# Reordering the ScalarE weight copies and moving one weight sum from GpSimd to VectorE in a seven-product ConvFFN

**Profile.** One profiled execution on the slowest core, in us unless ns is written; L12 is line 12 of the kernel. 1 busy time (PEld: TensorE's weight loads), 2 busy tenths in 40 slices (PEclk: granted clock), 3 DMA queues, 4 the chain that ended last, 5 costly groups with the idle time before them and its releaser, 6 DMA issues.

```text
span 1216.1 us, 21634 instructions
## 1 busy us (share of the span) xinstructions
PE 1186.7 (98%) x8636; PEld 1156.6 (95%) x8636; DVE 734.8 (60%) x1468; ACT 514.8 (42%) x881; POOL 615.8 (51%) x628
## 2 busy tenths in 40 slices
PE   7999999999999999999999999999999999999996
PEld 7887899999999999999999999999999999999996
DVE  5999556567845688455512754355785557855542
ACT  6333455444334454343522533344443444533354
POOL 4643435347954469542454323434588355874430
PEclk9999999999999999999999999999999999999998
DMA  6311134221342203422422222322223221232212
GB/s 239 111 36 26 44 81 135 91 69 35 105 139 70 83 22 105 140 74 66 124 85 87 69 80 70 121 71 70 69 71 139 70 83 56 70 139 82 67 40 78
DMA packets 33652, 103.74 MB, mean 85 GB/s; under 512 B 4880, under 2 KB 6928, under 8 KB 33552
## 3 DMA queue, kind: packets, MB, share of 16 engines
q1 hardware_dynamic: 29344, 98.40, 24.8%
q10 hardware_dynamic: 4224, 4.22, 1.1%
HBM read 98.29 MB, written 4.79 MB: 85 GB/s over the span
## 4 chain that ended last, share of the span: by engine, by line
PE 80%; DVE 9%; ACT 4%; POOL 4%; issue 2%; DMA 1%; ACTq 0%; SPq 0%; DVEq 0%
PE psum L398 62%; PE psum L593 12%; PE psum L494 3%; POOL w_lo L1259 2%; DVE psum L1749 2%; DVE psum L1637 2%; DVE block_lo L1637 2%; ACT psum L1022 1%; ACT w_hi L950 1%; DVE squares_sum L1848 1%; PE psum L438 1%; PE psum L673 1%; PE psum L446 0%; POOL arena L1274 0%; POOL w_raw L1285 0%
## 5 line engine op out<-in xcount | busy, mean ns | idle before, releaser
L398 PE MATMUL psum<-x_hi,w_hi 128*128 128x288 f32 x1856 | 401.8, 298 | 6.8 <-ACT w_hi L741 6.8
L398 PE MATMUL psum<-x_hi,w_lo 128*128 128x288 f32 x1856 | 398.5, 296 | 1.1 <-POOL w_lo L1179 1.1
L398 PE MATMUL psum<-x_lo,w_hi 128*128 128x288 f32 x1856 | 398.3, 296 | 0.0
L1179 POOL TENSOR_TENSOR w_lo<-w_raw,w_hi 128x1024 fp32r<-128x1024 f32 (+2 forms) x104 | 231.0, 2226 | 277.5 <-ACT w_hi L741 277.4
L398 PEld LDWEIGHTS psum<-x_hi,w_hi 128*128 128x128 f32 x1856 | 299.9, 189 | 9.0 <-ACT w_hi L741 6.8
L398 PEld LDWEIGHTS psum<-x_hi,w_lo 128*128 128x128 f32 x1856 | 299.9, 189 | 1.5 <-POOL w_lo L1179 1.5
L398 PEld LDWEIGHTS psum<-x_lo,w_hi 128*128 128x128 f32 x1856 | 300.0, 189 | 0.0
L1749 DVE SCALAR_TENSOR_TENSOR psum<-arena,params,psum 128x608 f32<-128x608 f32 x176 | 150.6, 855 | 88.5 <-ACT psum L1022 84.2
L1179 POOL TENSOR_TENSOR w_lo<-arena,w_hi 128x1024 fp32r<-128x1024 f32 (+1 forms) x52 | 120.2, 2311 | 131.7 <-ACT w_hi L741 131.7
L593 PE MATMUL psum<-block_hi,w_hi 128*128 128x288 f32 x448 | 132.7, 296 | 7.0 <-POOL w_lo L1259 7.0
L741 ACT ACTIVATE w_hi<-w_raw 128x1024 fp32r<-128x1024 f32 (+2 forms) x104 | 100.3, 969 | 88.5 <-PE psum L398 78.5
(11 more groups left out here) (184 smaller groups left out, 1502.3 us busy)
## 6 DMA issues: line engine op xcount, KB each, us to landing
w_raw<-in_w_up SPq DMA_DIRECT2D x44, 512.0 KB, 3.3
arena<-in_w_up SPq DMA_DIRECT2D x44, 512.0 KB, 3.3
w_raw<-in_w_down SPq DMA_DIRECT2D x16, 512.0 KB, 3.6
arena<-in_w_down SPq DMA_DIRECT2D x16, 512.0 KB, 3.7
w_raw<-in_w_in_c SPq DMA_DIRECT2D x16, 512.0 KB, 3.2
w_raw<-in_w_in_ab SPq DMA_DIRECT2D x12, 512.0 KB, 3.7
w_raw<-in_w_out_ab SPq DMA_DIRECT2D x16, 256.0 KB, 2.6
w_raw<-in_w_out_c SPq DMA_DIRECT2D x8, 512.0 KB, 3.3
```

The source lines that it names most:

```text
L398: last = nc.tensor.matmul(PS[:, 2 * (q % 2 if slot is None else slot) + half, 0:HALF], w[q][:, k * P:(k + 1) * P], r[:, r_at, half * HALF: ...
L1179: nc.gpsimd.tensor_tensor(w_lo[slot][:, 0:nk * P], raws[RAW_SLOT[RAW[u]]][:, 0:nk * P], w_hi[slot][:, 0:nk * P].bitcast(F32), ALU.subtract ...
```

**Old kernel.**

- median of 3 runs: 1217.85 us (1217.67 to 1220.06)
- the profiled execution, its own time: 1217.85 us
- its span: 1216.1 us
- TensorE matmuls busy: 1186.7 us (98%)
- VectorE, ScalarE, GpSimd busy: 734.8, 514.8, 615.8 us (60%, 42%, 51%)
- mean granted TensorE clock, share of full speed: 0.996
- TensorE's waits at the block products (L593), by the trace for GpSimd's splits (L1259): 7.0 us in 4 waits, the longest 1.8

**Computes.**

```python
h = rmsnorm(x, p["ffn_norm"][layer])
up = h @ p["w_up"][layer]                       # 1024 -> 2 x 2816
c, fb = causal_dwconv(up, ffn_bufs[layer], p["ffn_conv_w"][layer], p["ffn_conv_b"][layer])   # 3 taps
x = x + (jax.nn.silu(c[..., :D_FF]) * c[..., D_FF:]) @ p["w_down"][layer]   # 2816 -> 1024
```

**Patch.** On ScalarE the copies of weight blocks 5 to 7 (`block_hi`) are put behind `blocks_hi` of the last hidden tile and its `second_copy`, instead of ahead of them. The sum of pair 1, kind 6, goes from GpSimd (behind the split of block 7) to VectorE (behind `take_p5(1)`, ahead of `take_p2(0)`). The semaphore counts follow: five sums a stage on GpSimd, eleven on VectorE.

```diff
-    POOL_SUMS = [(0, 5), (1, 5), (0, 6), (0, 3), (0, 7), (1, 6)]
-    VECTOR_SUMS = [(p, k) for p, ks in ((1, (3, 7)), (2, (5, 6, 3, 7)), (3, (5, 6, 3, 7))) for k in ks]
+    POOL_SUMS = [(0, 5), (1, 5), (0, 6), (0, 3), (0, 7)]
+    VECTOR_SUMS = [(p, k) for p, ks in ((1, (6, 3, 7)), (2, (5, 6, 3, 7)), (3, (5, 6, 3, 7))) for k in ks]
...
@@ ScalarE, ffn @@
                     if FAST[g]:
                         copy_p1(ud, 0)
-                        for m in range(5, 8):
-                            block_hi(layer, g, m)
 
                         def second_copy():
                             act.wait_ge(tap_ready, (nt + c0) * 2)
                             copy_p1(ud, 1)
                         blocks_hi(nt - 1, second_copy)
+                        for m in range(5, 8):
+                            block_hi(layer, g, m)
                         for m in range(8, MS):
...
@@ GpSimd, block_sum @@
                 elif kind == 6:
                     pool.wait_ge(raw_ready[RAW_SLOT[r]], RAW_COUNT[r] * 16)
-                    pool.wait_ge(w_sum_pool, turn * 6 + p + 1)
-                    if p:
-                        pool.wait_ge(lo_ready, ud + AT[p - 1, 6] + 1)
+                    pool.wait_ge(w_sum_pool, turn * 5 + 1)
                     ins = nc.gpsimd.tensor_tensor(s2, s1, first[:, lower], ALU.subtract)
...
@@ GpSimd, ffn @@
                         for m in range(5, MS):
                             block_lo(layer, g, m)
-                            if m == AT[0, 7]:
-                                block_sum(layer, g, 1, 6)
...
@@ VectorE, block_sum @@
                 elif kind == 6:
                     dve.wait_ge(raw_ready[RAW_SLOT[r]], RAW_COUNT[r] * 16)
                     dve.wait_ge(lo_ready, ud + AT[p - 1, 6] + 1)
-                    dve.wait_ge(w_sum, done)
+                    if p == 1:
+                        dve.wait_ge(w_sum_pool, turn * 5 + 5)
+                    else:
+                        dve.wait_ge(w_sum, done)
                     ins = nc.vector.tensor_tensor(s2, s1, first[:, lower], ALU.subtract)
                 elif kind == 3:
-                    if p == 1:
-                        dve.wait_ge(w_sum_pool, turn * 6 + 6)
-                    else:
-                        dve.wait_ge(w_sum, done)
+                    dve.wait_ge(w_sum, done)
...
@@ VectorE, ffn @@
                         take_p5(0)
                         take_p5(1)
+                        block_sum(layer, g, 1, 6)
                         take_p2(0)
                         block_sum(layer, g, 1, 3)
```

More of the change, by code:

```diff
@@ L936, in block_source @@
                     return second[:, upper], loaded(r + 1)
-                made = (w_sum_pool, turn * 6 + POOL_SUMS.index((p, kind)) + 1) if (p, kind) in POOL_SUMS else \
-                    (w_sum, turn * 10 + VECTOR_SUMS.index((p, kind)) + 1)
+                made = (w_sum_pool, turn * 5 + POOL_SUMS.index((p, kind)) + 1) if (p, kind) in POOL_SUMS else \
+                    (w_sum, turn * 11 + VECTOR_SUMS.index((p, kind)) + 1)
                 where = {5: w_sums[:, p % 2, lower], 6: w_sums[:, 2, lower], 3: w_sums[:, 3, lower], 7: second[:, lower]}
@@ L1264, in block_sum @@
                 nk = GROUPS[g][1] // 2
-                ud = U_FFN[layer] + U_GROUP[g] + 2 * GROUPS[g][1]
                 turn = layer * sum(FAST) + g
@@ L1270, in block_sum @@
                 s1, s2, s4 = w_sums[:, p % 2, lower], w_sums[:, 2, lower], w_sums[:, 3, lower]
-                done = turn * 6 + POOL_SUMS.index((p, kind))
+                done = turn * 5 + POOL_SUMS.index((p, kind))
                 if kind == 5:
@@ L1603, in block_sum @@
                 s1, s2, s4 = w_sums[:, p % 2, lower], w_sums[:, 2, lower], w_sums[:, 3, lower]
-                done = turn * 10 + VECTOR_SUMS.index((p, kind))
+                done = turn * 11 + VECTOR_SUMS.index((p, kind))
                 if kind == 5:
```

**Predicted.** The prediction took TensorE to bound each block stage except for one wait. Four stages at 2.7 us lost, 10.8 us, and a little for lost lead gave 1229.0 us, range 1226.0 to 1233.0.

**Outcome.** Slower: a run takes 1.4% more time than it did.

The changed kernel took 1235.84 us (1234.74 to 1236.64), the kernel before 1217.97 us (1217.67 to 1220.06, now the median of four runs): the ratio is 1.0142, with a 95% interval of 1.0125 to 1.016. That is slower by 17.9 us, where some 11 us were forecast. The profiled execution took 1235.07 us, its span is 1233.3 us (1216.1 before), and the mean granted clock fell from 0.996 to 0.987.

What follows compares the result with a forecast made beforehand.

Steps and rivals of the forecast that it cites:

- The releaser of the wait before: TensorE's 1.72 us wait before block 5: ended by VectorE's `take_p1(1)` add freeing PSUM bank 2, not by GpSimd's split.
- No gain from the earlier hidden blocks: ScalarE's copies of blocks 5 to 7 cost nothing; `blocks_hi` waits for VectorE's product until 300.38 us, so comes no earlier.
- The length of the wait: TensorE before block 5: copy 0.6 us, split 1.3 us, restart near 306.5 instead of 303.81 us, 2.7 us lost a stage.
- GpSimd's smaller lead: Block 8 split near 309.0 us, wanted about 311.3: GpSimd still leads narrowly; "a little" added for lost lead.
- The step that failed: Sum over four block stages: 4 x 2.7 = 10.8 us and a little, with 276 matmuls behind the wait taking 37.03 us.
- The strongest other side: Block stages: wait is GpSimd's; lighter GpSimd and earlier hidden blocks remove four times 1.72 us, about 1211 us; faster 0.03.

**Why the prediction was right about the direction and wrong about the size.**

**The main cause.** ScalarE's copies of weight blocks 5 to 7 stand behind the last hidden tile's block copies, which must wait for VectorE. With that reorder alone in the kernel before, 1218.8 us became 1235.0 us; with the copies put back and only the weight sum moved, it took 1218.1 us, no measurable difference (ratio 0.9991, 0.998 to 1.0002). The late copy does two things in each of the four block stages. TensorE waits 4.4 us for block 5's split instead of 1.7 us for a PSUM bank, 10.5 us over four stages by the traces. And behind the longer stop TensorE's granted clock is 0.50 for some 3.5 to 4.6 us, so that the 276 matmuls of a stage from block 5 on take 38.6 to 39.1 us instead of 37.0 to 37.3, another 6.9 us over four stages.

**The releaser of the wait before.** The prediction read the 1.72 us wait of the kernel before as ending with VectorE's add that frees bank 2, against the trace, which names GpSimd's split. That was right: with the add put ahead of the hidden blocks and GpSimd left as it was, block 5 started without a wait and the time fell from 1218.8 to 1214.8 us. It did not fall by all four waits, since 0.97 us of each came back one block later. The times had shown it: the add ended at 303.25 + 0.45 = 303.70 us, 0.11 us before the restart at 303.81, while block 5's split, the first of the two in the upper row, had been done since about 299.56 + 1.26 = 300.8 us, and even block 7's, in the lower, since 303.31. GpSimd's timeline before (start us, us, instruction):

```profile
299.56 2.52 POOL L1259 TENSOR_TENSOR w_lo<-arena,w_hi 128x512 fp32r<-128x512 f32 x2
302.04 1.27 POOL L1259 TENSOR_TENSOR w_lo<-w_raw,w_hi 128x512 fp32r<-128x512 f32 x1
```

In the changed kernel it is the other way round: the add ends at 303.27 us, block 5's split near 305.94, and TensorE resumes at 306.01.

**No gain from the earlier hidden blocks.** The prediction said that the copies cost nothing where they stood, since the hidden blocks wait for VectorE's product. That held: in the changed kernel ScalarE's first block copy starts 0.04 us after that product (299.15 + 0.80 = 299.95, then 299.99 us), as it did before (300.38, then 300.42), with 2.62 us of idle time ahead of it.

**The length of the wait.** The prediction worked out 2.7 us more a stage, from one copy of 0.6 us and one split of 1.3 us behind the last block copy. Measured: 4.37 - 1.72 = 2.65 us. GpSimd's smaller lead, for which the prediction added "a little", cost nothing: TensorE has just one wait on splits in each stage, four in all, and no more than that when it ran at the full clock, with the wait filled by extra matmuls.

**The step that failed.** The sum stopped at 4 x 2.7 = 10.8 us and the little for GpSimd's lead. It assumed that the matmuls behind the wait run at the rate read from the kernel before, 37.03 us for 276, and put a slower clock at nothing without a reason. They run so only if the clock stays up. Behind that kernel's stops of about 1.7 us it did: in the 4.6 us behind the first one 34 matmuls started at a granted clock of 1.00. Behind the 4.37 us stop 19 started, at 0.50, 0.24 us apart instead of 0.13. The term that was left out is 155.3 - 148.4 = 6.9 us, and 10.5 + 6.9 = 17.4 us stands beside a measured 17.9. When 30 extra matmuls a stage kept TensorE at work through the wait, the clock stayed at 1.00, the 276 matmuls took 37.1 to 37.4 us, and the kernel took 1228.8 us, close to the 1229.0 us that was forecast. So the forecast was the right price of the wait alone, and the clock was the rest.

The profile before held a sign of this that the prediction passed over. Behind TensorE's first wait, 6.80 us at the kernel's start, the matmuls also started 0.24 us apart (two to a row, 0.48 us from row to row):

```profile
6.80 0.85 PE L398 MATMUL psum<-x_hi,w_hi 128*128 128x288 f32 x2 [6.80 <-ACT w_hi L741]
...
11.00 0.68 PE L398 MATMUL psum<-x_hi,w_lo 128*128 128x288 f32 x2
11.48 0.68 PE L398 MATMUL psum<-x_hi,w_hi 128*128 128x288 f32 x2
```

The granted clock reads 1.00 there, so that the clock was the cause at that place is not shown.

The Trainium skill's page "TensorE: Matmul & The Clock Gate", in Part 1 on the HAM clock gate, describes two states of TensorE's clock, 1.2 GHz after idleness and 2.4 GHz after activity. The traces of the block stages agree: clear of a change the granted clock reads 0.50 or 1.00, and each stop of about 4.4 us is followed by a stretch at 0.50, the stops of about 1.7 us by none.

**The strongest other side** was that the wait was GpSimd's, that a lighter GpSimd and earlier hidden blocks would remove it, and that the kernel would take about 1211 us. The run with only the sum moved, which keeps GpSimd lighter and the copies early, left the wait at 7.0 us in all and the time unchanged. The hidden blocks came no earlier, as said above.

**What to carry to other kernels.**

When a change lengthens TensorE's stop, price two things: the stop, and the matmuls behind it at the slower clock. That the clock stays up behind the stops that the profile before holds says nothing about a longer one, so allow for the second term in the range. Before moving work ahead of or behind other work on an in-order engine, look whether the engine was waiting at that place: the copies that were "in the way" filled time in which ScalarE had nothing else to do. And where the named releaser had long been done by the restart, look for the instruction that ended just ahead of it.

**What the runs showed of the hardware that was not expected.**

The clock need not be down when TensorE restarts, and stops of one length do not cost the same. With only the copies moved, the first six matmuls behind the stop of 4.35 us in the first stage ran at a granted clock of 1.00, from the second on 0.13 us apart, and only then came 3.5 us at 0.51. In the first stage of the changed kernel the clock had fallen during the stop, and the matmuls were slow from the first on; in its fourth stage it fell behind the restart. The last 1.5 us of the first stop (columns as in the windows above), and then the restart of the fourth stage:

```profile
304.50:306.00 1.50, 0.00 (x0) 0.00 (x0) 0.96 (x3) 1.50 (x4) 1.31 (x2) 0.50 0.00 0
```

```profile
1061.11 0.40 PE L593 MATMUL psum<-block_hi,w_hi 128*128 128x288 f32 x1 [4.40 <-POOL w_lo L1259]
1061.35 0.29 PE L593 MATMUL psum<-block_lo,w_hi 128*128 128x288 f32 x1
1061.48 0.31 PE L593 MATMUL psum<-block_hi,w_lo 128*128 128x288 f32 x1
...
1061.82 0.44 PE L593 MATMUL psum<-block_lo,w_hi 128*128 128x288 f32 x1
1062.06 0.44 PE L593 MATMUL psum<-block_hi,w_lo 128*128 128x288 f32 x1
```

The price of a stage in slow matmuls, with nearly equal stops of 4.4 us, ran from 1.55 to 2.1 us (38.59 - 37.04 and 39.14 - 37.03).
